# Order of the u and v gathers on GpSimd in a retrieval layer: in turn, or in fours

**Profile.** One profiled execution on the slowest core, in us unless ns is written; L12 is line 12 of the kernel. 1 busy time (PEld: TensorE's weight loads), 2 busy tenths in 40 slices (PEclk: granted clock), 3 DMA queues, 4 the chain that ended last, 5 costly groups with the idle time before them and its releaser, 6 DMA issues.

```text
span 4729.9 us, 47123 instructions
## 1 busy us (share of the span) xinstructions
PE 2934.9 (62%) x16545; PEld 1772.7 (37%) x16545; DVE 2536.7 (54%) x5693; ACT 581.9 (12%) x1203; POOL 2680.1 (57%) x2513
## 2 busy tenths in 40 slices
PE   2888999897883575777366644555534344533344
PEld 1766777665763562433133322323201112300000
DVE  2884060242215896897665448467466556567311
ACT  1111151232110012333100100000000000000000
POOL 2222322133321567877776668667677777777675
PEclk7899999887987787888688776777767666565666
DMA  7223221589974999999999999999999999999998
GB/s 279 89 86 140 78 101 61 198 299 343 373 281 166 364 385 411 376 361 391 411 399 419 419 418 351 412 417 415 411 380 408 403 408 403 403 420 404 353 367 305
DMA packets 468719, 1550.14 MB, mean 328 GB/s; under 512 B 51638, under 2 KB 108407, under 8 KB 453084
## 3 DMA queue, kind: packets, MB, share of 16 engines
q0 software_dynamic: 351376, 1271.99, 68.7%
q1 hardware_dynamic: 116268, 262.92, 14.7%
q10 hardware_dynamic: 864, 12.58, 0.7%
HBM read 1482.18 MB, written 65.23 MB: 327 GB/s over the span
## 4 chain that ended last, share of the span: by engine, by line
POOL 30%; DMA 20%; PE 15%; issue 11%; DVE 5%; POOLq 1%; SPq 0%; ACT 0%; DVEq 0%; ACTq 0%
POOL v_rows L980 16%; DMA v_rows<-in_peer_v,expertsT 15%; POOL u_rows L971 14%; PE ps_y L1304 6%; DMA u_rows<-in_peer_u,experts 3%; DMA v_rows<-in_cache_v 2%; PE ps_bank L1158 2%; DVE u_rows L1873 2%; PE ps_bank L1164 2%; PE ps_bank L1082 1%; PE ps_y L1263 1%; PE ps_bank L1085 1%; PE ps_y L1222 0%; PE ps_bank L1106 0%; PE ps_y L1241 0%
## 5 line engine op out<-in xcount | busy, mean ns | idle before, releaser
L1873 DVE CUSTOM_DVE_ANT_0 u_rows<-u_rows,h_rows 128x1024 f32<-128x1024 f32 x1056 | 1292.1, 1225 | 1099.6 <-DMA u_rows<-in_peer_u,experts 903.4
L1304 PE MATMUL ps_y<-v_rows,w_columns 128*32 128x512 f32 x4224 | 844.4, 940 | 1396.0 <-DMA v_rows<-in_peer_v,expertsT 1359.4
L980 POOL DMA_INDIRECT v_rows<-in_peer_v,expertsT x1056 | 1162.6, 1101 | 507.4 <-issue 289.0
L971 POOL DMA_INDIRECT u_rows<-in_peer_u,experts x1024 | 1096.3, 1071 | 451.3 <-issue 294.3
L1304 PEld LDWEIGHTS ps_y<-v_rows,w_columns 128*32 128x32 f32 x4224 | 169.5, 146 | 1930.5 <-issue 1929.1
L365 PE MATMUL ps_z<-w_in_high,hT_high 128*128 128x512 f32 (+1 forms) x1008 | 402.3, 399 | 27.5 <-ACTq L389 25.3
L365 PE MATMUL ps_z<-w_in_high,hT_low 128*128 128x512 f32 (+1 forms) x1008 | 399.2, 396 | 0.0
L365 PE MATMUL ps_z<-w_in_low,hT_high 128*128 128x512 f32 (+1 forms) x1008 | 397.9, 395 | 0.0
L340 POOL CAST w_in_high<-w_in_buf 128x4096 fp32r<-128x4096 f32 x13 | 48.1, 3701 | 488.8 <-PE ps_z L365 460.4
L1164 PE MATMUL ps_bank<-turned_a,weights 128*128 128x256 f32 (+1 forms) x1280 | 275.5, 376 | 0.9 <-ACT turned_a L1327 0.9
L1158 PE MATMUL ps_bank<-weights,turned_a 128*128 128x256 f32 (+1 forms) x1152 | 266.6, 392 | 1.8 <-ACT turned_a L1327 1.8
(11 more groups left out here) (241 smaller groups left out, 3527.0 us busy)
## 6 DMA issues: line engine op xcount, KB each, us to landing
u_rows<-in_cache_kT POOLq DMA_DIRECT2D x128, 512.0 KB, 6.0
v_rows<-in_cache_v POOLq DMA_DIRECT2D x128, 512.0 KB, 6.1
weights<-in_peer_w_q SPq DMA_DIRECT2D x40, 1024.0 KB, 7.7
w_in_buf<-in_w_in POOLq DMA_DIRECT2D x14, 2048.0 KB, 9.4
scratch_z<-z_out SPq DMA_DIRECT2D x112, 256.0 KB, 2.0
weights<-in_w_att_out SPq DMA_DIRECT2D x20, 1024.0 KB, 17.8
weights<-in_w_gm_out SPq DMA_DIRECT2D x20, 1024.0 KB, 7.9
weights<-in_w_out SPq DMA_DIRECT2D x20, 1024.0 KB, 8.2
```

Source lines behind the costliest of these rows:

```text
L971: pool.indirect_dma_start(ur[:, n % RU, :], None, g.peer_u, bass.IndirectOffsetOnAxis(ap=col, axis=0)).then_inc(s_ur[n % RU], 16)
L980: pool.indirect_dma_start(vr[:, n % RV, :], None, g.peer_v, bass.IndirectOffsetOnAxis(ap=idxT[:, t % 3, k:k + 1], axis=0)).then_inc(s_vr[n ...
L1304: last = nc.tensor.matmul(ps_y[32 * j:32 * (j + 1), b:b + CB], wcol[:, base:base + 32], vr[:, (V0[t] + i + j) % RV, b:b + CB], start=r == ...
L1873: nc.vector.tensor_tensor_reduce(ur[:, n % RU, :], ur[:, n % RU, :], hrow[:, t % 2, :], 1.0, 0.0, ALU.mult, ALU.add, a[:, s:s + 1]).then_i ...
```

**Old kernel.**

- median of 3 runs: 4717.27 us (4716.36 to 4722.96)
- profiled execution, its own time: 4731.59 us
- its span in the trace: 4729.9 us
- PE busy: 2934.9 us (62%)
- DVE busy: 2536.7 us (54%)
- GpSimd (POOL) busy: 2680.1 us (57%)
- v gathers, u gathers on GpSimd: 1056, mean 1101 ns; 1024, mean 1071 ns
- GpSimd's queue: 1271.99 MB, 68.7% of the DMA engines' span
- HBM traffic: 327 GB/s over the span

**Reference program.**

```python
idx = jnp.take_along_axis(cidx, sel, axis=-1)
g = jax.nn.softmax(top_s, axis=-1)
a = jnp.einsum('td,thkd->thk', xb, u_tab[idx], preferred_element_type=jnp.float32)
wgt = (g * jax.nn.gelu(a, approximate=False)).astype(xb.dtype)
return jnp.einsum('thk,thkd->td', wgt, v_tab[idx])
```

**Patch.** GpSimd issues the u gathers of four steps and then the four v gathers of one sum. In the stretch of the packed sample tokens (one u, then four v) the order is as it was. No gather, wait or buffer is added or taken away.

```diff
                     for i in range(max(nu, nv)):
                         if t <= PT and i % (P // nu) == 0 and i * nu // P < nu:
                             u_rows(t, i * nu // P)
-                        if i < nv:
-                            v_rows(t - 1, i)
+                        if i % GP4 == GP4 - 1 and i < nv:
+                            for n in range(i + 1 - GP4, i + 1):
+                                v_rows(t - 1, n)
```

**Forecast.** The prediction took the DMA engines as the bound: rates rising to 416 GB/s, 3.0% over about 2670 us, would give about 80 us. It took half, 40 us, and forecast 4677 us, range 4622 to 4720.

**Effect.** Run time went up by 1.2%.

The kernel is slower: 4778.68 us against 4718.94 us in the runs beside it, a ratio of 1.0125 with a 95% interval of 1.0112 to 1.0139. The forecast was 4677 us.

A forecast was written before the change was run, and what follows sets the result against it.

The forecast's parts named there:

- its sum: GpSimd's gather issues: 0.95 us plus a 0.31 us gap, about 1.25 us each; 9 gathers take 11.3 us, 12 take 15.0.
- the waits for PE: First v gather of a group waiting for its buffer: 104 waits, 194.9 us; most should go in the new order.
- the u side: u gathers' buffers: they stay 16 gathers apart, so no wait of like size comes in.
- what this is worth: End-to-end gain from fewer waits: about 80 us if DMA rates rose to 416 GB/s; half taken, 40 us.
- the way to the other side: Bunched dot products on DVE hold up GpSimd's issues or fill u buffers: 0.02 us per gather, 4750 us; slower 0.11.
- the bound: DMA engines, at a share of 1.00 to 1.02 where the change acts, limit what reaches the end.

**Why the prediction was wrong.**

**The main cause.** GpSimd was held inside its gathers by DVE's dot products. A gather that starts from 0.05 us behind the start of a dot product to 0.125 us before its end is held, and ends 0.82 us behind that end (0.81 to 0.82 us for eight in ten of 662 such gathers in the kernel after). The change raised these holds: in the profiled executions the gathers' time beyond 0.945 us each, the held time, went from 299 to 416 us. Two runs show that this is the cause. With the dot product replaced by a plain sum of the same length, which reads one tensor and holds no gather, the order in fours took 4649 us and the order in turn 4660 us; the loss of 60 us was gone. With the dot products kept, and the selection steps (the search for the next tile's experts, which DVE does between them) moved to behind every fourth, the order in fours took 0.996 of the kernel before, where the change alone took 1.0125. The step of the prediction that failed is its sum, which went by a fixed 0.95 us for every gather and had no term for these holds.

Nearly all of the loss lies in one tile. From its first gather to its last the stage is 40 us longer in the trace of the kernel after, and 36 of these lie in the last full tile of 128 tokens (from its first u gather to the first of the sample tokens). GpSimd waits for PE there for about 2 us with either order, so a hold has no wait to take the place of. All six kernels, us:

| kernel | held, last full tile | the tile |
|---|---|---|
| in turn, plain sum | 2.5 | 341.3 |
| in fours, plain sum | 8.7 | 346.6 |
| in turn (before) | 11.2 | 343.8 |
| in fours, selection steps moved | 18.8 | 348.3 |
| in turn, selection steps moved | 43.4 | 373.4 |
| in fours (after) | 49.8 | 380.2 |

In the three tiles ahead of it the change raised the held time by 24, 18 and 28 us, the waits for PE fell by 26, 12 and 18 us, and the tiles took only 3, 9 and 13 us more.

The Trainium skill, "SBUF — State Buffer", section "Who interferes with whom", says that a DVE instruction with two inputs in SBUF contends with a GpSimd instruction that reads SBUF, and that `tensor_reduce` never does on trn2. The traces agree on both: 364 us held by dot products with the change, and 0.002 us per gather beside plain sums. The Trainium skill, "SBUF — State Buffer", section "SBUF: two separate sides", says that whichever of the two starts first gets the shared ports for its whole instruction and the other fully blocks. The traces agree where the dot product is first. Where the gather is first they differ, and the measurement decides: 318 dot products that started 0.05 to 0.15 us behind a gather in the kernel before took 1.23 us (median), as the others did, and those gathers took 0.945 us. Only 68 dot products there took longer, up to 1.29 us, and beside each a gather started between 0.03 us before it and 0.04 us after.

**Why fours meet more dot products.** In the old order a u row arrived with every second gather. 702 of the 1055 distances between dot product starts were 2.3 to 3.5 us, about two of GpSimd's 1.25 us, so a dot product and a selection step fitted between two u gathers. With the change four u rows arrive together and DVE runs through them with a selection step behind each: 423 distances are 1.3 to 2.3 us, neither one nor two of GpSimd's steps, and gathers start in the middle of dot products (706 more than 0.125 us before the end, against 556). With the steps behind every fourth dot product, 370 distances are under 1.3 us (166 with the change alone), in step with 1.25 us. The same regrouping in the old order, where it breaks the step, cost 1.05%. That a step out of time is what makes them meet is a reading of these counts; that the selection steps between the dot products set the loss is shown by the run that moved them.

**Right in direction, not in size: the waits for PE.** The prediction said that v gathers wait for PE because 9 gathers (11.3 us) lie where 12.5 us are needed, and that 12 (15.0 us) would end most of this. These waits fell from 218.4 to 127.3 us over the kernel, but not by the order alone: where GpSimd is held longer, it has less to wait for (in the old order with the selection steps moved, 49 us more held time went with 29 us less of these waits). With the plain sum in both orders they were 379.7 us in turn and 333.4 us in fours. The 12.5 us came from one row of the trace. From start to landing a v gather took 8.7 us (median, 1500 to 4400 us) before, but 5.3 to 27.3 us in all, and 13.4 us in fours with the plain sum; with 3.67 us of PE behind it that is past the 15.0 us of 12 gathers. No like wait came in on the u side.

**Wrong: what this is worth.** The prediction took half of 80 us for it, from DMA rates. With the holds gone it was worth nothing that these runs can tell: the orders differ by 11 us, 0.2%, with overlapping intervals. Both then ran at 411 to 413 GB/s in a window where the kernel before had 399, and GpSimd waited more, not less, which fits DMA engines that set the pace. With the holds in place some of it shows: in the third tile, where the held time rose by 9 us only, the waits for PE fell from 28.7 to 8.0 us and the tile from 383.8 to 375.1 us. What it is worth over the whole kernel with holds as before, no run shows.

**Wrong: the terms left out of the sum.** The prediction counted 0.95 us for every issue, while the page before had means of 1.07 and 1.10 us; it never asked where that 0.14 us came from, and its sum has no term for it. It named holds by DVE as the way to the other side, at 0.02 us on each of 1792 gathers; the measured rise was 117 us of busy time over them, 0.065 us each. GpSimd's account in the two profiles: 117 us more busy, 91 us less waiting for PE, 15 us more in other gaps, 40 us in sum. The gathers began 9 us earlier and 3 us more passed behind the last, which leaves the 34 us between the spans. The medians of the timed runs differ by 60 us: the profiled execution of the kernel before took 13 us more than its median, that of the kernel after 13 us less.

**Wrong: the bound.** A DMA share of 1.00 to 1.02 was read as full engines. It stood at 399 GB/s as well as at 411 to 413, so it could not tell a full queue from one that GpSimd fed late. (A small slip beside it: the windows have DVE busy for 57 to 59%, not 57% in each.)

**What to carry to other kernels.**

Where GpSimd issues gathers beside DVE instructions with two inputs in SBUF, take the mean of an issue against its shortest, and look at what DVE was doing when the long ones started; that difference belongs in the sum. Then ask by tile whether GpSimd has a wait there that a hold can take the place of: here 39 us more of holds cost 36 us where it had none, and 28 us cost 13 us where it had one. A reordering of issues changes when the data arrive, so also when DVE runs, so also which issues are held. Judge whether DMA is full by its bytes per second against the best window, not by its busy share alone.

**What the runs showed of the hardware that was not expected.**

The hold depends on the start to within some hundredths of a us. A gather that starts 0.1 us ahead of a dot product is not lengthened (0.945 us) and does not lengthen it (1.23 us). One that starts in a dot product's last 0.125 us is not held by it either. One that starts in between ends 0.82 us behind the dot product's end, so that behind one dot product it takes up to 2.0 us. A DVE instruction of the same operation and size (TENSOR_TENSOR, 128x1024) with one input in PSUM did not hold a gather (0.94 us), and the next one, with both inputs in SBUF, did (1.82 us).

And a wait that goes need not give its time back: in the old order the plain sum took 243 us of held time away (299 to 56 us), and the kernel gained 1.4%, some 68 us beside its runs of before, while the waits for PE rose by 161 us and those for DVE by 106 us.
